# Twelve modulation chunks: products on VectorE during the mlps, TensorE adds the rows

## The edit

Of each next layer's chunks, 2 to 8 (in layer 0) and 4 to 8 (in layer 1) leave the turns of attention. In layer 0 one goes ahead of every second `up`, in layer 1 one ahead of each of the first five `down`. VectorE multiplies the first tile of the chunk by the condition of its rows and adds the other seven to the same 128x512 row with one instruction each, every one waiting for the one before. TensorE then multiplies the row with a column of ones, behind the mlp's own job, and VectorE adds the bias. The chunks that stay in attention shift to turn 10. Chunks 4 to 8 of the second block are formed for the tokens alone. Three small operations on `amp` that need them move from the context's norm to a place behind `z`.

```diff
--- before.py
+++ after.py
@@ -184,10 +184,17 @@
     out = []
     if l == 0 and 0 <= turn < 12 - FIRST_ADA:
         out.append(("ada", 0, FIRST_ADA + turn))
-    own = {0: {8: [0], 9: [1], 10: [2, 3], 12: [4, 5], 14: [6], 16: [7], 18: [8], MLP_NORM: [9, 10, 11]},
-           1: {MIX_NORM: [0, 1, 2], 9: [3], 10: [4], 12: [5], 14: [6], 16: [7], 18: [8], MLP_NORM: [9, 10, 11]}}
+    own = {0: {10: [0, 1], MLP_NORM: [9, 10, 11]},
+           1: {MIX_NORM: [0, 1, 2], 10: [3], MLP_NORM: [9, 10, 11]}}
     out.extend((*next_modulation(l), c) for c in own[l].get(turn, []))
     return out
+
+
+def mlp_modulations(l, what, i):
+
+    at = {0: {("up", 2 * n): 2 + n for n in range(7)},
+          1: {("down", n): 4 + n for n in range(5)}}[l]
+    return [(*next_modulation(l), at[what, i])] if (what, i) in at else []
 
 
 def weight_chunks():
@@ -198,9 +205,12 @@
         for n, c in enumerate(range(c0, c1, step)):
             out.append(((name, l, n), array, l, 0, rows, c, min(step, c1 - c)))
 
+    def modulation_chunks(now):
+        for name, nl, c in now:
+            out.append(((name, nl, c), "ada_w" if name == "ada" else "mod_w_2", nl, 0, D, 512 * c, 512))
+
     def side(l, turn):
-        for name, nl, c in side_modulations(l, turn):
-            out.append(((name, nl, c), "ada_w" if name == "ada" else "mod_w_2", nl, 0, D, 512 * c, 512))
+        modulation_chunks(side_modulations(l, turn))
 
     for c in ADA_ORDER:
         out.append((("ada", 0, c), "ada_w", 0, 0, D, 512 * c, 512))
@@ -221,8 +231,12 @@
         out.append((("wb", l, 0), "w_branch_b", l, 0, 256, 0, D))
         cols("wo", "w_out", l, 0, D)
         side(l, MLP_NORM)
-        cols("up", "w_mlp_up", l, 0, D_FF)
-        cols("down", "w_mlp_down", l, 0, D, rows=D_FF, step=128)
+        for n in range(8):
+            modulation_chunks(mlp_modulations(l, "up", 2 * n))
+            out.append((("up", l, n), "w_mlp_up", l, 0, D, 512 * n, 512))
+        for n in range(8):
+            modulation_chunks(mlp_modulations(l, "down", n))
+            out.append((("down", l, n), "w_mlp_down", l, 0, D_FF, 128 * n, 128))
     cols("hy", "w_in_2", 0, 0, 1536)
     cols("rw", "w_in_2", 0, 1536, 3328)
     out.insert(len(out) - 2, out.pop())
@@ -452,10 +466,14 @@
             self.modulations([])
             for i in range(16):
                 add(("up", l, i), "v", [("up", l, i // 2)] if i % 2 else [])
+                for key in mlp_modulations(l, "up", i):
+                    add(key, "v", [key])
                 for step in context_steps(l, i):
                     self.context(*step)
             for j in range(8):
                 add(("down", l, j), "v", [("down", l, j)])
+                for key in mlp_modulations(l, "down", j):
+                    add(key, "v", [key])
 
     def add(self, key, engine, chunks=()):
         n = len(self.order)
@@ -711,6 +729,15 @@
 
             return ar(A_WORK + 5120 + 512 * (jobs.row[key] % 4), 512)
 
+        def sum_row(l, c):
+
+            return ar((A_WORK + 5120 if l == 0 else B_HF) + 512 * (c % 2), 512)
+
+        def mod_target(name, nl, c, n):
+
+            to, bias = (mods[nl % 2], ("ada_b", nl)) if name == "ada" else (mod, "mod_b")
+            return to[:, 4 * c:4 * c + 4, 0:n], wide(cols_of(bias)[:, 4 * c:4 * c + 4], n)
+
         def cond(i):
 
 
@@ -748,6 +775,7 @@
         oa_squared, oa_ready = sem("oa_squared"), sem("oa_ready")
         rowmax_b, exp_b, weights_b = sem("rowmax_b"), sem("exp_b"), sem("weights_b")
         relu_ready = sem("relu_ready")
+        mod_summed = sem("mod_summed")
         gated, mix_ready = sem("gated"), sem("mix_ready")
         stored = sem("stored")
 
@@ -1225,6 +1253,11 @@
             z = ar(B_Z, CT, SEQ)
             v.tensor_tensor(z, z, u[:, 4:8], ALU.mult).then_inc(z_ready, 1)
 
+            emptied(dve, ("mod", 0, 8))
+            chain(v.scalar_tensor_tensor(out=amp[:, 2, :], in0=mod[:, 32:40, 0], scalar=1.0, in1=cols_of("norm2_pre"),
+                                         op0=ALU.add, op1=ALU.mult))
+            for i, g, s in ((3, "norm1_post", 16), (4, "norm2_post", 40)):
+                chain(v.tensor_tensor(amp[:, i, :], mod[:, s:s + 8, 0], cols_of(g), ALU.mult))
             keep = stat[:, 16:30]
             chain(v.tensor_tensor(keep, cols_of("mu0"), cols_of("mu1"), ALU.add))
             chain(v.tensor_scalar(keep, keep, -1.0, 1.0, ALU.mult, ALU.add))
@@ -2112,6 +2145,7 @@
             act.wait_ge(vectors_loaded, 16)
             for to, name in ((cond(0), "c"), (cond(1)[:, :, 0:16], "c_lat"), (cond(1)[:, :, 16:32], "c_ctx")):
                 nc.scalar.activation(to, wide(cols_of(name), to.shape[2]), ACT.Silu).then_inc(cond_ready, 1)
+            nc.scalar.activation(amp[:, 5, :], cols_of("c_lat"), ACT.Silu).then_inc(cond_ready, 1)
             act.wait_ge(angles_ready, 1)
             nc.scalar.activation(rope[:, 1, :], ar(0, SEQ), ACT.Sin).then_inc(rope_ready, 1)
             act.wait_ge(angles_ready, 2)
@@ -2263,12 +2297,34 @@
             def modulations(now):
                 for name, l, c in before:
                     key = (name, l, c)
-                    to, bias = (mods[l % 2], ("ada_b", l)) if name == "ada" else (mod, "mod_b")
                     n = 1 if name == "ada" else 2
+                    to, bias = mod_target(name, l, c, n)
                     b = filled(dve, key)
-                    free(v.tensor_tensor(to[:, 4 * c:4 * c + 4, 0:n], b[:, 0:4 * n].rearrange("p (a b) -> p a b", b=n),
-                                         wide(cols_of(bias)[:, 4 * c:4 * c + 4], n), ALU.add), key)
+                    free(v.tensor_tensor(to, b[:, 0:4 * n].rearrange("p (a b) -> p a b", b=n), bias, ALU.add), key)
                 before[:] = now
+
+            def mlp_sums(l, what, i):
+
+                for key in mlp_modulations(l, what, i):
+                    n = chunk_at[key]
+                    if l == 0:
+                        dve.wait_ge(cond_ready, 4)
+                    dve.wait_ge(slot_loaded[slot_of(n)], 16 * loads(n))
+                    w, row = slot_view(key), sum_row(l, key[2])
+                    of = (lambda k: cond(0)[:, k, 0:1]) if l == 0 else (lambda k: amp[:, 5, k:k + 1])
+                    chain(v.tensor_scalar(row, w[:, 0], of(0), None, ALU.mult))
+                    for k in range(1, KT):
+                        ins = v.scalar_tensor_tensor(out=row, in0=w[:, k], scalar=of(k), in1=row, op0=ALU.mult, op1=ALU.add)
+                        if k < KT - 1:
+                            chain(ins)
+                    ins.then_inc(mod_summed, 1)
+
+            def mlp_biases(l, what, i):
+
+                for key in mlp_modulations(l, what, i):
+                    to, bias = mod_target(*key, 1)
+                    b = filled(dve, key)
+                    free(v.tensor_tensor(to, b[:, 0:4].rearrange("p (a b) -> p a b", b=1), bias, ALU.add), key)
 
             def context(what, n):
                 if what == "cT":
@@ -2278,11 +2334,9 @@
                                            b[:, :].rearrange("p (a b) -> p a b", b=P)), ("cT", n, q))
                 elif what == "norm":
                     emptied(dve, ("mod", 0, 11))
-                    for i, g, s, w in ((0, "norm1_pre", 8, 0), (1, "norm1_pre", 8, 1), (2, "norm2_pre", 32, 0)):
-                        chain(v.scalar_tensor_tensor(out=amp[:, i, :], in0=mod[:, s:s + 8, w], scalar=1.0, in1=cols_of(g),
+                    for i, w in ((0, 0), (1, 1)):
+                        chain(v.scalar_tensor_tensor(out=amp[:, i, :], in0=mod[:, 8:16, w], scalar=1.0, in1=cols_of("norm1_pre"),
                                                      op0=ALU.add, op1=ALU.mult))
-                    for i, g, s in ((3, "norm1_post", 16), (4, "norm2_post", 40)):
-                        chain(v.tensor_tensor(amp[:, i, :], mod[:, s:s + 8, 0], cols_of(g), ALU.mult))
                     norm("ctx", 0, ar(B_CT, KT, SEQ), lambda k: amp[:, 1, k:k + 1], hT[:, 1])
                 elif what in ("f1", "f2"):
                     key, low = (what, 0), slice(0, 64)
@@ -2485,17 +2539,21 @@
                 modulations(side_modulations(l, MLP_NORM))
                 modulations([])
                 for i in range(16):
+                    mlp_sums(l, "up", i)
                     b = filled(dve, ("up", l, i))
 
                     dve.wait_ge(relu_ready, 16 * l + i + 1)
                     r = ar(A_QK + 512 * i, 512)
                     free(v.tensor_tensor(r, r, b[:, :], ALU.mult), ("up", l, i))
+                    mlp_biases(l, "up", i)
                     for step in context_steps(l, i):
                         context(*step)
                 for j in range(8):
+                    mlp_sums(l, "down", j)
                     b = filled(dve, ("down", l, j))
                     free(v.scalar_tensor_tensor(out=xT[:, j], in0=b[:, 0:SEQ], scalar=mods[l % 2][:, 40 + j, 0:1], in1=xT[:, j],
                                                 op0=ALU.mult, op1=ALU.add), ("down", l, j))
```

(15 more changed lines are left out.)

## The program it belongs to

```python
m = silu(c) @ ada_w[l] + ada_b[l]          # first block, layer l: (1024) @ (1024 x 6144)
m_lat = silu(c_2) @ mod_w_2 + mod_b_2      # second block, tokens
m_ctx = silu(c_ctx_2) @ mod_w_2 + mod_b_2  # second block, context: m_ctx[0], m_ctx[1] are used
h_ctx = rmsnorm(ctx, norm1_pre) * (1.0 + m_ctx[1]) + m_ctx[0]
h = rmsnorm(x, norm1_pre) * (1.0 + m_lat[1]) + m_lat[0]
x = x + m_lat[2] * rmsnorm(mixed, norm1_post)
h2 = rmsnorm(x, norm2_pre) * (1.0 + m_lat[4]) + m_lat[3]
x = x + m_lat[5] * rmsnorm(moe, norm2_post)
```

## Where the time went without the edit

| | |
|---|---|
| time before, median of 3 | 2928.76 us (2928.3 to 2930.73) |
| the profiled execution | 2929.43 us, span 2927.6 us |
| PE busy | 2596.9 us, 89% |
| PEld busy | 1840.4 us, 63% |
| DVE busy | 832.7 us, 28% |
| ACT busy | 539.1 us, 18% |
| chain that ended last | PE 67%, DMA 25%, DVE 5%, ACT 2%, issue 1% |
| HBM | 227 GB/s over the span |

### Its profile

One profiled execution on the slowest core, in us unless ns is written; L12 is line 12 of the kernel. 1 busy time (PEld: TensorE's weight loads), 2 busy tenths in 40 slices (PEclk: granted clock), 3 DMA queues, 4 the chain that ended last, 5 costly groups with the idle time before them and its releaser, 6 DMA issues.

```text
span 2927.6 us, 37135 instructions
## 1 busy us (share of the span) xinstructions
PE 2596.9 (89%) x15696; PEld 1840.4 (63%) x15696; DVE 832.7 (28%) x1479; ACT 539.1 (18%) x1068; POOL 107.5 (4%) x116
## 2 busy tenths in 40 slices
PE   6999999999999999999978899999778677777777
PEld 4757677887757778887568888775334333333333
DVE  2533421002634412002585542222111111111112
ACT  2115411001116211002233422111000000000001
POOL 0100000000100010000011110000000000000000
PEclk8999999999999999999988888998877887888788
DMA  7335755444332663342000001446999999999998
GB/s 303 118 117 226 315 204 201 148 166 182 137 130 87 244 256 134 129 152 103 0 1 1 1 2 58 172 195 254 428 429 429 428 429 427 429 429 428 429 428 359
DMA packets 48721, 666.72 MB, mean 228 GB/s; under 512 B 5498, under 2 KB 5669, under 8 KB 7520
## 3 DMA queue, kind: packets, MB, share of 16 engines
q1 hardware_dynamic: 46656, 656.65, 55.5%
q0 software_dynamic: 1952, 8.40, 0.8%
HBM read 663.98 MB, written 1.05 MB: 227 GB/s over the span
## 4 chain that ended last, share of the span: by engine, by line
PE 67%; DMA 25%; DVE 5%; ACT 2%; issue 1%; POOL 0%; DVEq 0%; POOLq 0%
PE bank L2529 53%; DMA ring<-exp_w 23%; PE bank L2537 7%; PE bank L2541 2%; PE bank L2739 2%; PE bank L1764 1%; DMA arena<-x 1%; PE bank L2558 1%; DMA arena<-exp_w 1%; PE bank L1790 1%; ACT hT L2090 0%; DVE hT L2411 0%; ACT arena L2214 0%; PE bank L2759 0%; DVE arena L1247 0%
## 5 line engine op out<-in xcount | busy, mean ns | idle before, releaser
L2529 PE MATMUL bank<-hT,ring 128*128 128x256 f32 (+2 forms) x3232 | 743.6, 391 | 9.6 <-ACT hT L2090 6.3
L2529 PEld LDWEIGHTS bank<-hT,ring 128*128 128x128 f32 x3232 | 615.0, 195 | 141.0 <-issue 60.8
L2537 PE MATMUL bank<-ring,arena 128*32 128x512 f32 (+1 forms) x2528 | 302.4, 615 | 134.3 <-DMA ring<-exp_w 132.5
L2529 PE MATMUL bank<-arena,ring 128*128 128x256 f32 x1600 | 349.5, 381 | 5.9 <-POOL arena L2062 2.7
L2529 PEld LDWEIGHTS bank<-arena,ring 128*128 128x128 f32 x1600 | 304.6, 191 | 49.0 <-POOL arena L2062 3.6
L2537 PEld LDWEIGHTS bank<-ring,arena 128*32 128x32 f32 x2528 | 83.3, 120 | 300.5 <-issue 191.5
L2537 PE MATMUL bank<-arena 128*32 128x256 f32 (+1 forms) x1552 | 180.2, 626 | 75.6 <-DMA arena<-exp_w 61.6
L2529 PEld LDWEIGHTS bank<-vec,arena 128*128 128x128 f32 x1344 | 181.3, 217 | 85.7 <-issue 78.7
L2529 PE MATMUL bank<-arena 64*128 64x128 f32 (+4 forms) x1156 | 208.1, 377 | 12.2 <-DVE arena L1340 11.3
L2529 PE MATMUL bank<-vec,arena 128*128 128x32 f32 (+2 forms) x1344 | 189.1, 294 | 4.9 <-ACT arena L2095 4.9
L2529 PEld LDWEIGHTS bank<-arena 64*128 64x128 f32 (+1 forms) x1156 | 140.5, 197 | 71.4 <-issue 60.0
(11 more groups left out here) (306 smaller groups left out, 1974.5 us busy)
## 6 DMA issues: line engine op xcount, KB each, us to landing
ring<-exp_w SPq DMA_DIRECT2D x126, 2048.0 KB, 26.4
arena<-exp_w SPq DMA_DIRECT2D x65, 2048.0 KB, 25.7
ring<-w_in SPq DMA_DIRECT2D x38, 2048.0 KB, 8.2
ring<-ada_w SPq DMA_DIRECT2D x24, 2048.0 KB, 10.0
ring<-w_mlp_up SPq DMA_DIRECT2D x16, 2048.0 KB, 8.3
ring<-w_mlp_down SPq DMA_DIRECT2D x16, 2048.0 KB, 8.1
ring<-mod_w SPq DMA_DIRECT2D x12, 2048.0 KB, 8.3
ring<-w_out SPq DMA_DIRECT2D x6, 2048.0 KB, 8.1
```

Of the source, the lines that this page charges most:

```text
L2529: mm = nc.tensor.matmul(out_, a, b, start=(i == 0), stop=(i == len(pairs) - 1))
L2537: mm = nc.tensor.matmul(o, a, b, start=(i < 4), stop=(i >= len(pairs) - 4))
```

## A guess before measuring

Attention and mlps were taken as bound by TensorE. -22.2 (products) + 6.2 (exposed waits) + 4.2 (late sums) = -11.8 us; 0.5 back for operations after z gives -11.3 us: 2918 us, range 2907 to 2930 us.

## Timing with the edit

New time over old: 0.9956, so close to no change.

| | before | changed |
|---|---|---|
| median | 2928.56 us (2928.3 to 2930.73, 4 runs) | 2916.75 us (2913.02 to 2918.45, 4 runs) |
| profiled execution's span | 2927.6 us | 2914.5 us |
| PE busy | 2596.9 us | 2570.3 us |
| DVE busy | 832.7 us | 899.7 us |
| ACT busy | 539.1 us | 531.4 us |

The changed kernel is faster by 11.8 us; the ratio is 0.9956, with a 95% interval of 0.9939 to 0.9974, which is 7.6 to 17.9 us. The forecast was 2918 us.

A forecast was written before the change was run, and what follows sets the result against it.

The forecast's parts named there:

- twelve wide products off TensorE: Attention, seven chunks in layer 0 and five in layer 1: products of 1.85 us each disappear from TensorE, 22.2 us saved.
- column steps, out of attention and into the mlps: TensorE's columns, 1.05 us per chunk in attention, only move into the mlps; taken as even.
- waits that the chunks had filled: Attention: exposed waits of 1.7 us (last turn), 0.5 (branch B), 0.9 (attention A); 3.1 us a layer, 6.2 us lost.
- late sums of layer 0: Layer 0's mlp: six sums of 6.0 us beside jobs of 6.91 us end 0.7 us late, 4.2 us lost.
- three small operations after z: Operations moved to behind z: they give 0.5 us of the gain back.
- That the saving reaches the end: What TensorE saves ahead of the experts should reach the kernel's end one to one.
- The length of a sum: VectorE in the mlps: about 0.42 + 7 x 0.74 us and small gaps, 6.0 us for one sum.
- The way to a slower kernel that the prediction named: Layer 0: dependent VectorE operations of 1.2 us make six sums nearly 4 us late; about 2936 us; slower 0.13.
- What a late sum costs: Layer 0's mlp: each of six sums ends 0.7 us late, and that lateness is its cost.
- The first sum: Layer 0's mlp: it starts level with up 0 and is not among the six late ones.

## Looking back

### Why the prediction was right, and where its terms were off

The forecast was 2918 us (2907 to 2930), faster; 2916.75 us were measured. The main cause is the one it named: TensorE sets the pace in attention and in the mlps, and the change takes twelve wide products of 1.85 us, 22.2 us, off it. With seven of them put back on TensorE, in their new place in layer 0's mlp, the kernel took 2925.72 us, 9.0 us more, and one product again cost 1.86 us from start to start.

Term by term, in us, from the two traces. A sum is VectorE's eight operations for one chunk, and a column step the eight small matmuls with which TensorE turns its row into columns. The +5.9 are what attention's own lengths leave when the products and column steps are taken out of them.

| term | forecast | measured |
|---|---|---|
| twelve wide products off TensorE | -22.2 | -22.2 |
| column steps, out of attention and into the mlps | 0 | 12 x 0.92 out, 10.3 in: -0.7 |
| waits that the chunks had filled | +6.2 | +5.9 |
| late sums of layer 0 | +4.2 | +4.9 |
| three small operations after z | +0.5 | 0 |
| sum | -11.3 | -12.1 |

- **The total.** Right, and closer than its parts. The terms are off by -0.7, -0.3, +0.7 and -0.5 us, 0.8 us together, and the medians, 11.8 us apart, fix the gain only to 7.6 to 17.9 us.
- **That the saving reaches the end.** Right. The starts of TensorE's work differ by 12.0 us at 1559 us, by 12.1 at the first expert product (2002.32 against 1990.25) and by 13.1 at the last; nothing swallows it on the way, though the experts wait for DMA. Where the last microsecond comes from, no run here shows.
- **Waits that the chunks had filled.** Right in kind and nearly in size. The last turn waits 1.64 us for VectorE's weights (forecast 1.7), branch B 0.38 us for the copy (0.5), and the product behind attention A's last transposes 0.78 us for ScalarE (0.9). The net of attention says the same: 7 x (1.85 + 0.92) = 19.4 us of work left layer 0's and it became 16.6 us shorter, so 2.8 us were exposed; in layer 1 13.9 less 10.7 are 3.1 us. The three waits are not all of it, though. Behind the third both layers show one that the forecast did not have, for ScalarE's square of attention A's output: 0.88 us in layer 0 (at 327.90 us), 1.15 in layer 1. Against it, a wait for VectorE further on shrinks by 0.53 and 0.40 us (1.12 and 0.99 before, 0.59 after), and column steps that stay in attention cost about 0.1 us less each where no wide product stands ahead. That these nearly cancel is luck.
- **The length of a sum.** Forecast 6.0 us, measured 5.98 (456.56 to 462.54): 0.48 us for the first tile and seven of 0.78 us from start to start. The forecast took an operation over 512 columns as the same operation over 256 (0.48 us) and added the 0.26 us by which another kind of operation is longer over 512 than over 256. That held: 0.752 us busy, forecast 0.74. The way to a slower kernel that the prediction named needed 1.2 us.
- **What a late sum costs.** Mis-sized. The forecast took the 0.7 us by which VectorE is late. TensorE waits 0.57 us, and pays another 0.24 us for the end of its last product, which nothing overlaps (14.06 us for two jobs, 13.82 where another follows): 0.81 us, six times. With layer 0's sums moved ahead of the `down` jobs of 13.9 us the waits went; one `down` job, which has as many matmuls as two `up` jobs, takes 14.70 us there with its column step (565.74 to 580.44), against 15.51 for two `up` jobs with theirs, and the kernel took 2910.65 us.
- **The first sum.** Right: it causes no wait. VectorE is done at 443.41 us; the first `up`, at a low clock, ends at 447.26, and one of 6.91 us would have ended at 444.2.
- **Three operations after z.** Wrong: forecast 0.5 us, measured nothing. VectorE begins them at 1366.9 us while TensorE works on; the starts of TensorE's work differ by the same 10.5 us ahead of z and behind it (at 1317, 1380 and 1482 us), so the step lay off the path, and the forecast had not looked at who waits there.
- **The clock.** Not in the sum. Stretches in which the granted clock is low lie elsewhere in the two profiled executions. In the mlps the changed kernel takes 4.8 us beyond its terms: 1.5 to 1.7 in layer 0, where the first `up` ran at 0.69 (437 to 447 us) and before at 0.86 (456 to 466 us), and about 3.1 in layer 1. With the twelve chunks left out entirely (2901.0 us) the first `up` was as slow (0.70), and of layer 1's 3.1 us the comparison with that kernel leaves 2.7. Outside the mlps the changed kernel gains 4.7 us in this pair that no term has: 0.5 ahead of 67 us, 1.5 in the norm ahead of layer 0's mlp (0.66 between 441 and 446 us before, 1.00 between 423 and 428 after), 1.7 behind the next norm (0.61 between 692.6 and 700 us before, 0.77 between 686.7 and 694 after), 1.5 in the second block (0.66 between 1550 and 1555 us before, 1.00 between 1538 and 1543 after), less 0.5 lost ahead of layer 1's mlp. So -12.1 + 4.8 - 4.7 are the 12.0 us at 1559 us. That they cancel is luck of this pair, and no run here shows what places them.

The Trainium skill, VectorE: DVE Perf Modes, section on the TRN2 errata, gives (N + 151) / 0.96 ns for a float32 `tensor_tensor` add, which is 691 ns for 512 columns. The trace agrees for a product, with 687 ns for the square in the mlp; the sum's `scalar_tensor_tensor` of the same width, with a scalar of its own for each partition, took 752 ns.

The Trainium skill, TensorE: Matmul & The Clock Gate, Part 1, says that the clock has two states, 1.2 and 2.4 GHz. By that page, what reads 0.69 in a stretch is time at both; the granted clocks above, between 0.61 and 1.00, can be read so.

### What to carry over

An idle engine can take work off the one that sets the pace even at three times its price: 5.98 us of VectorE for 1.85 us of TensorE. What decides is whether the whole chain fits under the job beside it, with the other engine's earlier duties counted, since a late result costs its lateness and the end of the last product ahead of it. Ahead of jobs twice as long the sums of layer 0 cost nothing but their column steps: that kernel was 6.1 us better by the medians, whose intervals overlap, and its mlp 6.3 us shorter in the trace. Before work is taken out of a stage, look at what waits it filled: here 5.9 of 33 us removed from attention came back.

### What the runs showed beside it

A stop of TensorE behind a dense run costs more than the idle time that the trace shows: 14.06 us busy for two jobs ahead of each wait, 13.82 us where products follow. A column step, the same eight small matmuls, costs 0.81 us from start to start behind a `down` job, 0.88 us after a wait in `up`, and 0.92 us behind a wide product in attention; with that product gone it costs 0.81 us there too (321.33 to 322.14 us in the changed kernel).
